# Long and short matmuls of a split-precision product in turn, instead of in pairs

**Profiler page.** The page is one execution under the profiler, slowest core; times in us unless marked ns, Lnnn a source line. Parts: engine busy times, 40 slices in busy tenths (PEclk is TensorE's granted clock), DMA queues, the critical chain, the costliest instruction groups (busy, mean ns, idle before and its releaser), DMA issues.

```text
span 2025.7 us, 34215 instructions
## 1 busy us (share of the span) xinstructions
PE 1999.9 (99%) x11604; PEld 1747.6 (86%) x11604; DVE 1358.7 (67%) x1560; ACT 1057.6 (52%) x1438; POOL 8.7 (0%) x12
## 2 busy tenths in 40 slices
PE   9999999999999999999999999999999999999997
PEld 8888888888888888888888888888888888888886
DVE  7777676656655665667688887666566556656665
ACT  7555454444444444445588885544444444444453
POOL 1000000000000000000000000000000000000000
PEclk9999999999999999999999999999999999999998
DMA  8433556556565655565655555565566556555652
GB/s 276 141 104 115 195 169 207 190 184 193 180 197 177 199 190 188 180 195 175 209 178 185 180 166 183 176 207 187 186 186 187 195 178 197 187 188 178 202 171 90
DMA packets 365879, 368.12 MB, mean 182 GB/s; under 512 B 11536, under 2 KB 363920, under 8 KB 365712
## 3 DMA queue, kind: packets, MB, share of 16 engines
q1 hardware_dynamic: 365552, 365.53, 57.0%
q0 software_dynamic: 288, 2.10, 0.3%
HBM read 365.48 MB, written 2.10 MB: 181 GB/s over the span
## 4 chain that ended last, share of the span: by engine, by line
PE 90%; DVE 5%; ACT 2%; issue 2%; DMA 0%; DVEq 0%; ACTq 0%; SPq 0%
PE ps L1256 58%; PE ps L1259 29%; DVE w_lo L766 2%; PE aux L1276 1%; PE aux L1277 1%; PE aux L1278 1%; DVE xc L1145 0%; ACT L616 0%; DVE u L780 0%; PE aux L1292 0%; DVE v L1102 0%; PE aux L1329 0%; DMA h<-x_l_dram 0%; DVE h L1241 0%; ACT w_hi L343 0%
## 5 line engine op out<-in xcount | busy, mean ns | idle before, releaser
L766 DVE TENSOR_TENSOR w_lo<-w_raw,w_hi 128x1024 fp32r<-128x1024 f32 x678 | 816.7, 1223 | 336.3 <-ACT w_hi L343 335.2
L343 ACT ACTIVATE w_hi<-w_raw 128x1024 fp32r<-128x1024 f32 x678 | 701.7, 1054 | 434.7 <-PE ps L1259 432.1
L1256 PE MATMUL ps<-xn,w_hi 128*128 128x512 f32 x2880 | 908.4, 397 | 3.7 <-DVE xn L834 2.3
L1256 PE MATMUL ps<-mid,w_hi 128*128 128x512 f32 x2544 | 800.8, 396 | 1.9 <-DVE mid L903 1.5
L1259 PEld LDWEIGHTS ps<-xn,w_lo 128*128 128x128 f32 x2880 | 541.8, 188 | 128.3
L1259 PEld LDWEIGHTS ps<-mid,w_lo 128*128 128x128 f32 x2544 | 478.7, 188 | 113.2
L1259 PE MATMUL ps<-xn,w_lo 128*128 128x256 f32 x2880 | 566.7, 278 | 0.0
L1259 PE MATMUL ps<-mid,w_lo 128*128 128x256 f32 x2544 | 500.5, 278 | 0.0
L1256 PEld LDWEIGHTS ps<-xn,w_hi 128*128 128x128 f32 x2880 | 439.4, 189 | 5.8 <-issue 5.1
L1256 PEld LDWEIGHTS ps<-mid,w_hi 128*128 128x128 f32 x2544 | 388.0, 189 | 2.6 <-issue 2.6
L780 DVE TENSOR_TENSOR u<-ps,half 128x512 f32<-128x512 f32 x170 | 117.4, 691 | 182.9 <-ACT half L356 160.9
(11 more groups left out here) (154 smaller groups left out, 808.2 us busy)
## 6 DMA issues: line engine op xcount, KB each, us to landing
w_raw<-mlp_w_up_dram SPq DMA_DIRECT2D x256, 512.0 KB, 3.8
w_raw<-mlp_w_down_dram SPq DMA_DIRECT2D x256, 512.0 KB, 3.4
w_raw<-b_w_in_dram SPq DMA_DIRECT2D x64, 512.0 KB, 4.9
w_raw<-a_w_qkv_dram SPq DMA_DIRECT2D x40, 512.0 KB, 5.2
w_raw<-a_w_o_dram SPq DMA_DIRECT2D x32, 512.0 KB, 3.7
w_raw<-b_w_out_dram SPq DMA_DIRECT2D x32, 512.0 KB, 4.4
h<-x_l_dram SPq DMA_DIRECT2D x4, 512.0 KB, 8.5
gate_raw<-b_gate_a_w_dram SPq DMA_DIRECT2D x8, 256.0 KB, 2.8
```

Source lines behind the costliest of these rows:

```text
L343: nc.scalar.activation(w_hi[:, s, :, :], w_raw[:, slot, :, :], ACT.Copy).then_inc(hi_ready, 1)
L766: nc.vector.tensor_tensor(w_lo[:, s, :, :], w_raw[:, slot, :, :], w_hi[:, s, :, :].bitcast(F32), ALU.subtract).then_inc(lo_ready, 1)
L1256: nc.tensor.matmul(ps[:, 2 * half_i + b, :], hi[:, k, b * PART:(b + 1) * PART], operand[:, :, kt, :], start=kt == 0, stop=False)
```

**Old kernel.**

- time, median of 3 runs: 2025.28 us (2025.14 to 2028.07)
- profiled execution: its own time, span: 2027.66 us, 2025.7 us
- TensorE matmul (PE) busy: 1999.9 us, 99% of the span, 11604 matmuls
- TensorE weight load (PEld) busy: 1747.6 us, 86%, 11604 loads
- VectorE (DVE), ScalarE (ACT) busy: 1358.7 us (67%), 1057.6 us (52%)
- chain that ended last: long matmuls (L1256) 58%, short ones (L1259) 29%, DVE 5%
- mean granted TensorE clock: 0.995

**Reference program.**

```python
h = x
h = h + swa_sink_attention(rms_norm(h, g), w_qkv, b_qkv, sinks, w_o, b_o)      # layer 0
h = h + square(relu(rms_norm(h, g) @ w_up)) @ w_down                            # 2048 -> 8192 -> 2048
h = h + rglru_block(rms_norm(h, g), w_in, ..., w_out, b_out)                    # layer 1
h = h + square(relu(rms_norm(h, g) @ w_up)) @ w_down
out = rms_norm(h, g)
```

**Change tried.** Within a piece of four steps the order becomes: long on block 0, the short one on block 1 of the step before, long on block 1, the short one on block 0. The last short one of the piece follows behind the loop. What each matmul reads and writes, the number of matmuls and the semaphores are the same; the last matmul of the piece still signals `wts_used`.

```diff
@@ -1250,14 +1250,23 @@
                     pe.wait_ge(psum_free, q * 2 + half_i - 1)
                 pe.wait_ge(ready_sem, ready + 2 * s + 2)
                 hi, lo = late_w if late else (w_hi[:, s], w_lo[:, s])
+                def long(k, b):
+                    kt = s * CH_KT + k
+                    nc.tensor.matmul(ps[:, 2 * half_i + b, :], hi[:, k, b * PART:(b + 1) * PART],
+                                     operand[:, :, kt, :], start=kt == 0, stop=False)
+
+                def short(k, b):
+                    kt = s * CH_KT + k
+                    return nc.tensor.matmul(ps[:, 2 * half_i + b, TOK:2 * TOK], lo[:, k, b * PART:(b + 1) * PART],
+                                            operand[:, 0, kt, :], start=False, stop=kt == KT - 1)
+
                 for k in range(CH_KT):
-                    kt = s * CH_KT + k
-                    for b in range(2):
-                        nc.tensor.matmul(ps[:, 2 * half_i + b, :], hi[:, k, b * PART:(b + 1) * PART],
-                                         operand[:, :, kt, :], start=kt == 0, stop=False)
-                    for b in range(2):
-                        last = nc.tensor.matmul(ps[:, 2 * half_i + b, TOK:2 * TOK], lo[:, k, b * PART:(b + 1) * PART],
-                                                operand[:, 0, kt, :], start=False, stop=kt == KT - 1)
+                    long(k, 0)
+                    if k:
+                        short(k - 1, 1)
+                    long(k, 1)
+                    short(k, 0)
+                last = short(CH_KT - 1, 1)
                 last.then_inc(wts_used, 1)
 
             def pair(q, half_i, operand, ready_sem, ready, between=None):
```

**After the run.** The kernel now needs 0.93% more time.

The changed kernel takes 2044.46 us (median of 3 runs, 2044.33 to 2046.67) against 2025.28 us: 1.0093 times the time before, 95% interval 1.0075 to 1.0111. It is slower, by 19 us.

A forecast was written before the change was run, and what follows sets the result against it. TensorE was taken to bound the kernel through its matmul pitch; with each matmul's price unchanged in any order, the sum of changes was 0, giving 2024 us against 2025.28 us before, range 1985 to 2040 us.

The forecast's parts named there:

- What bounds the kernel: Whole kernel: TensorE bounds it, idle only 3.7 and 1.9 us, so only the pitch of a step's four matmuls counts.
- a price of each matmul by itself: Every step: 227 ns per long and 120 ns per short matmul, 694 ns in any order, so the change adds 0.
- 694 ns a step: Steady stretch before the change: 576 matmuls in 100 us give 694 ns a step, 1883 us over 2712 steps.
- the 0.47 us and 0.23 us: Steps before the change: two long matmuls start 0.47 us ahead of the short ones, two short 0.23 us before the next long.
- The price of a return to a block: Two returns a step to a block a short matmul just left: 10 ns each, adding 54 us; chance of slower 0.20.
- The gain that was hoped for as a rival: Short matmuls in a row: loads not quite hidden, 26 ns a step back, 71 us, making 1954 us; chance of faster 0.32.

**Why the prediction was wrong.**

The main cause: with long (512 columns) and short (256 columns) matmuls in turn, TensorE runs in one of two rhythms, about 693 ns a step (two long and two short ones) or 705 to 708 ns, where two long and two short ones in pairs hold 696 to 697 ns throughout. The changed kernel runs almost wholly in the slow one. With the places counted in where two pieces of four steps meet, a step takes 704.5 ns on average: 7.8 ns more than before, times 2712 steps, is 21 us, and the time rose by 19 us, from 2025.28 to 2044.46 us.

- **What bounds the kernel was right.** The prediction said that only the distance between matmul starts counts. After the change the waits of TensorE were no longer than before, the granted clock in steady stretches was 1.00 in both, and 570 matmuls instead of 576 ran in the same 100 us.
- **The step that failed: a price of each matmul by itself.** The prediction took 120 ns for a short matmul from a stream of short ones alone, got 227 ns for a long one by subtraction from 694 ns a step, and concluded that a step takes 694 ns in any order, so that the change costs nothing. The subtraction had one equation for one unknown and could not have shown otherwise. In the trace of the kernel before the distances already were 233 ns behind a long one and 115 ns behind a short one in the products, against 120 ns in the stream of short ones: a short one's distance wasn't one price in all places, by 5 ns, and the 0.47 us and 0.23 us that the prediction read for two long and two short ones already said so. In turn, the same matmuls take 230 + 117 ns a pair in one rhythm and 353 ns in the other. The 694 ns itself is a little off: of the 576 matmuls counted in 100 us two had begun before, and 574 make 697 ns a step. That it fits the fast rhythm (693 ns) is luck as far as the runs show, for it was the price of the order in pairs.
- **Why it is nearly always the slow rhythm.** Where two pieces of four steps meet (the seam), the change has two short and then two long matmuls. Behind an interruption the first piece can run at 347 ns a pair; the timeline shows five pairs in 1.73 us ahead of a seam and in 1.78 us behind it. With the order of lengths as in the change, seam included, but each short one on the block (the half of the weight columns that has its own PSUM bank) of the long one before it, the kernel took 2048.24 us and hardly ever left 702 to 708 ns. Strictly in turn with no seam, the executions of one and the same kernel spread from 2019.72 to 2048.62 us with each short one on the block of the long one before it. With the change's blocks and no seam one took 2037.03 us and four took 2046.35 to 2047.76 us. The profiled run of each had whole stretches in either rhythm. A seam thus throws the stream out of the fast rhythm; without one the fast rhythm can last, but need not come: the rhythm was seen to change at interruptions (another stage's matmuls, a wait), and most executions with the change's blocks were slow even so.
- **The price of a return to a block was not the reason.** The prediction named 10 ns at each return to a block that a short matmul has just left as the way to be slower. In pairs with only the two short ones swapped, which makes two returns a step, the kernel took 0.9991 to 1.0010 times the time before; with the MLPs' short ones in banks of their own, so that nothing returns there, it took 1.0079 to 1.0113 times, as slow as the change. Weight buffers read in turn cost nothing either (0.9993 to 1.0012 with the lengths in pairs). The run with the short ones swapped also takes the blocks in the order of the change (0, 1, 1, 0). That the order of the lengths is the cause follows from all this being ruled out and from every order in turn showing the slow rhythm, and none in pairs; no run tried other lengths.
- **The gain that was hoped for as a rival hardly exists.** The prediction's way to be faster was that 26 ns of a step are weight loads not hidden behind pairs of short ones, 71 us in all. The fast rhythm, where each short one does stand behind a long one, gives back 696.7 - 693.3 = 3.4 ns a step, at most 9 us over the kernel (an estimate; the best execution seen was 2019.72 us).

The Trainium skill's page "TensorE: Matmul & The Clock Gate", section "Back-to-back issue gap", says that in a stream of weight loads and matmuls the spacing is set by both, and gives N / 2.4 + 2.5 ns for a matmul by itself. By that formula a step would be 650 ns (an estimate), and the shortest rhythm seen is 693 ns, so the trace agrees that such a price by itself doesn't give the spacing; that the loads make up the rest no run here shows.

What stays open is what in TensorE makes two rhythms. Each weight load starts 2 or 3 ns after the start of a matmul in the fast rhythm and 2 to 5 ns after it in the slow one, and the trace gives it 187 to 190 ns in both, so no load is late by as much as the 6 ns a pair that the slow rhythm costs more. Nor is it shown what chooses the rhythm after an interruption.

**What to carry to other kernels.**

Where TensorE is busy all the time, read the distances from start to start, by what stands before and behind, and for a whole stretch at a time: a price got by subtraction from another stream says nothing of a new order. If the distances form a repeating pattern, expect other orders to have patterns of their own, perhaps two, and time the kernel often enough to see both. An order that always gives one rhythm, as the pairs do here, can be worth more than one that is sometimes a little faster.

**What was not expected of the hardware.**

- One instruction stream had two steady rates in the same execution at the same granted clock, 568 and 579 matmuls in 100 us, and kept each for hundreds of microseconds.
- Two short and two long matmuls in a stream that was otherwise in turn were enough to end the fast rate: five pairs took 1.73 us ahead of them and 1.78 us behind.
- Adding into a PSUM bank right behind another matmul into the same bank, twice a step, cost nothing that 10 runs could show (ratio 0.9991 to 1.0010).
